# The order of GpSimd's work around the short convolution: two Q weight groups ahead of the first two taps

### What does this kernel compute?

```python
def short_gated_conv(b, c, h, w_conv, b_conv):
    u = c * h
    y = lax.conv_general_dilated(u, w_conv[:, None, :].astype(u.dtype), window_strides=(1,),
        padding=[(CONV_K - 1, 0)], dimension_numbers=("NWC", "WIO", "NWC"), feature_group_count=CONV_WIDTH)
    return b * (y + b_conv)
...
        xn = rms_norm(x, norm_mix_g[l])
        z = jnp.einsum("bsd,dc->bsc", xn, w_in[l])     # columns [B | C | h | q | k | v], 512 each
...
        y_conv = short_gated_conv(gb, gc, hh, conv_w[l], conv_b[l])
        y_attn = chunk_band_attention(q, k, v, q_norm_g[l], k_norm_g[l], rel_bias[l])
        y_mix = jnp.concatenate(
            [group_rms_norm(y_conv, conv_out_g[l], CONV_GROUP),
             group_rms_norm(y_attn, attn_out_g[l], HEAD_DIM)], axis=-1)
        x = x + jnp.einsum("bsc,cd->bsd", y_mix, w_out[l])
        xn = rms_norm(x, norm_mlp_g[l])
        hid = jnp.square(jax.nn.relu(jnp.einsum("bsd,df->bsf", xn, w_mlp_in[l])))
        x = x + jnp.einsum("bsf,fd->bsd", hid, w_mlp_out[l])
```

### Which lines change?

The low parts of groups 8 and 9 (both Q groups) are taken out of the loop that follows the first two convolution steps and put in front of these steps. The low parts of groups 10 and 11 (both V groups) stay behind them. Nothing else is touched.

```diff
             x_gain(3)
             for n in X_POOL[2:]:
                 x_gain(n)
-            for g in range(FIRST, W_Q):
+            for g in range(FIRST, W_V):
                 low(g)
 
             pool.wait_ge(s["conv_in"], 16)
             pool.wait_ge(s["u_done"], 1)
             tap(t0, u[:, :], cprm[:, CW2], ALU.mult)
             pool.wait_ge(s["tap_done"], 1)
             tap(t0, t0[:, :], cprm[:, CBIAS], ALU.add)
-            for g in range(W_Q, W_O):
+            for g in range(W_V, W_O):
                 low(g)
             pool.wait_ge(s["shift_in"], 64)
             pool.wait_ge(s["prev_in"], 32)
```

### What does the profiler show before the change?

How to read it: one execution, slowest core, us unless ns; L and a number is a source line. 1 busy time by engine, 2 the same in 40 slices (tenths; PEclk the granted TensorE clock), 3 DMA queues, 4 the chain that set the end, 5 groups by cost and what they waited for, 6 DMA issues and landing times.

```text
span 258.6 us, 2778 instructions; the slowest of 8 cores (241.0 to 258.6 us)
## 1 busy us (share of the span) xinstructions
PE 242.5 (94%) x1048; PEld 198.4 (77%) x1048; DVE 176.5 (68%) x191; ACT 145.8 (56%) x159; POOL 136.9 (53%) x64
## 2 busy tenths in 40 slices
PE   7698999999709999999999999999999999999994
PEld 7466887667507888889998877888888888888883
DVE  2556769789870554622773699989999976767622
ACT  3455894699700455626234386496757575757600
POOL 1215413448999900215600187369875479798840
PEclk9689999999965988888888888888888888888899
DMA  5999999999877711316485499999999999930002
GB/s 132 236 368 318 317 342 336 345 241 297 263 232 234 247 70 48 104 41 219 169 283 203 166 272 321 328 348 360 329 340 343 317 318 326 317 148 0 0 0 81
DMA packets 11748, 60.50 MB, mean 234 GB/s; under 512 B 1493, under 2 KB 1749, under 8 KB 5718
## 3 DMA queue, kind: packets, MB, share of 16 engines
q1 hardware_dynamic: 11590, 60.31, 71.2%
q10 hardware_dynamic: 144, 0.01, 0.0%
HBM read 59.26 MB, written 0.52 MB: 231 GB/s over the span
## 4 chain that ended last, share of the span: by engine, by line
PE 69%; ACT 8%; POOL 7%; DVE 6%; SPq 4%; DMA 3%; issue 2%; DVEq 0%; ACTq 0%
PE ps L931 20%; PE ps L932 19%; PE ps L933 19%; PE ps L1043 4%; DMA xraw<-xT 3%; ACT whi L444 3%; POOL wlo L396 3%; POOL t L400 3%; SPq L312 3%; PE ps L1023 2%; PE ps L1034 2%; DVE wlo L668 2%; ACT junk L468 2%; PE ps L1125 2%; ACT kS L444 1%
## 5 line engine op out<-in xcount | busy, mean ns | idle before, releaser
L396 POOL TENSOR_TENSOR wlo<-raw,whi 128x512 fp32r<-128x512 f32 (+1 forms) x37 | 92.6, 2514 | 84.5 <-ACT whi L444 84.5
L444 ACT ACTIVATE whi<-raw 128x2048 fp32r<-128x2048 f32 (+1 forms) x45 | 75.3, 1684 | 22.8 <-PE ps L933 16.5
L668 DVE TENSOR_TENSOR wlo<-raw,whi 128x1536 fp32r<-128x1536 f32 x36 | 70.8, 1976 | 17.1 <-ACT whi L444 16.9
L931 PE MATMUL ps<-whi,xhi 128*128 128x512 f32 x112 | 48.8, 436 | 11.7 <-POOL wlo L396 7.7
L932 PE MATMUL ps<-whi,xlo 128*128 128x512 f32 x112 | 47.3, 422 | 0.0
L933 PE MATMUL ps<-wlo,xhi 128*128 128x512 f32 x112 | 47.2, 422 | 0.0
L931 PEld LDWEIGHTS ps<-whi,xhi 128*128 128x128 f32 x112 | 23.3, 208 | 20.6 <-POOL wlo L396 8.1
L931 PE MATMUL ps<-whi,hT 128*128 128x512 f32 x64 | 28.1, 440 | 0.0
L931 PE MATMUL ps<-whi,hidT 128*128 128x512 f32 x64 | 27.9, 437 | 0.0
L932 PE MATMUL ps<-whi,hT 128*128 128x512 f32 x64 | 27.7, 433 | 0.0
L933 PEld LDWEIGHTS ps<-wlo,xhi 128*128 128x128 f32 x112 | 23.3, 208 | 5.2
(11 more groups left out here) (116 smaller groups left out, 348.9 us busy)
## 6 DMA issues: line engine op xcount, KB each, us to landing
raw<-w_all SPq DMA_DIRECT2D x37, 1024.0 KB, 7.6
raw_more<-w_all SPq DMA_DIRECT2D x9, 1024.0 KB, 8.0
bias<-bias SPq DMA_DIRECT2D x8, 320.0 KB, 3.1
raw<-w_all SPq DMA_DIRECT2D x8, 256.0 KB, 8.7
xback<-xtok SPq DMA_DIRECT2D x4, 512.0 KB, 14.2
xraw<-xT SPq DMA_DIRECT2D x3, 512.0 KB, 11.9
xraw<-xT SPq DMA_DIRECT2D x4, 256.0 KB, 7.6
cprm<-convp SPq DMA_DIRECT2D x1, 1024.0 KB, 8.3
```

Of the source, the lines that this page charges most:

```text
L396: nc.gpsimd.tensor_tensor(low_of(g)[:, j], raw_of(g)[:, j], whi[:, g % NHI, j].bitcast(F32), ALU.subtract).then_inc(s["lo_p"], 1)
L444: return act.activation(o, i, ACT.Copy, **kw)
L668: vec.tensor_tensor(low_of(g)[:, j], raw_of(g)[:, j], whi[:, g % NHI, j].bitcast(F32), ALU.subtract).then_inc(s["lo_v"], 1)
L931: mm(o, lhs(0, j), hi_, start=start and j == 0, stop=False)
```

### How fast was the old version?

| | |
|---|---|
| median of 3 runs | 262.07 us (260.99, 262.07, 262.37) |
| span of the profiled execution, slowest core | 258.6 us (8 cores: 241.0 to 258.6) |
| PE busy | 242.5 us, 94% |
| DVE busy | 176.5 us, 68% |
| ACT busy | 145.8 us, 56% |
| POOL busy | 136.9 us, 53% |
| HBM read | 59.26 MB, 231 GB/s over the span |

### What happened to the run time?

Change in run time: -7.6%.

| | before | after |
|---|---|---|
| median of 4 runs | 262.22 us (260.99 to 263.31) | 242.56 us (241.00, 242.47, 242.66, 252.87) |
| span of the profiled execution, slowest core | 258.6 us | 239.2 us |
| ratio to before, 95% interval | | 0.924 (0.918 to 0.931) |

The kernel became 7.6% faster, 19.7 us, nearly four times the 5.2 us that were forecast, and fell out of the range. The run of 252.87 us is left out of the ratio: in it cores 4 and 5 had a mean granted clock of 0.86 and 0.87, which is the very thing that this document is about.

What follows compares the result with a forecast made beforehand. TensorE was taken to bound the kernel. Of its resuming 7.2 us earlier, 5.9 stay at the fourth V tile, counted as 5.2 us with a possible low clock, so 262.22 us becomes 256.9 us, range 252.5 to 260.8.

Steps and rivals of the forecast that it cites:

- The step that failed: In the MLP and later stages, TensorE's granted clock of 0.81 most likely stays; no gain was counted for it.
- The case named for the other side: A shorter rest brings the 0.81 clock forward to about 65 us, giving 263.5 us; chance of slower 0.08.
- The wait itself: At the Q and V groups, TensorE resumes some 7.2 us earlier, then waits some 3.3 us for V's first low part.
- The size of the shift: At the fourth V tile, 5.9 of 7.2 us stay; 5.2 us counted after allowing for a low clock.
- a low clock after the second wait: In the V groups, matmuls may run at a low clock after TensorE's new wait; 0.7 us set aside.
- the second wait: After three V tiles, at 76.5 us, TensorE waits some 3.3 us for GpSimd's first V low part, near 79.8.

Runs made afterwards that it cites:

- a pause of 5.0 to 5.4 us: The kernel before with only group 8's low part moved in front of the two convolution steps, group 9's left behind them; 244.77, 245.76, 258.11 and 259.28 us.

### Why was the prediction right in its direction and wrong in its size?

**The main cause.** The forecast was 256.9 us (252.5 to 260.8), 5.2 less than before; measured were 242.6, 19.7 less. Most of the gain is TensorE's clock, not the wait that the change shortens. Before, TensorE paused 6.6 to 7.7 us on every core at about 70 us. Its granted clock fell to 0.50 of 2.4 GHz, came back to 1.00, and went to 0.81 on six of the eight cores, from between 84 and 88 us until about 248 us. After the change the pause is 3.0 us; on four cores (0, 2, 5 and 7, the slowest among them) the clock still falls to 0.50 for some 3 us and then is 1.00 and stays there, on the other four it does not fall at all. From the attention's first score matmul to the end, which the change does not touch, the slowest core needed 159.3 us before and 145.5 after: 13.8 of the 19.4 us between the profiled executions.

**What shows it.** With the changed kernel and only TensorE's long pause put back, the time was 261.6 us beside 261.4 for the kernel before. With the old kernel and its old order on GpSimd, but 32 unused matmuls in the pause, it was 244.3 us, and no core had 0.81. The two runs move the pause and GpSimd's order apart, and time and clock go with the pause. This is shown for the pause at this place and on one chip.

**The step that failed.** The prediction said that the 0.81 clock of the later stages most likely stays as well. So it treated 0.81 as a property of those stages, though the trace before held the counterexample: cores 2 and 3 ran the same stages at 1.00 and ended at 241.0 and 245.2 us while the others took 256.6 to 258.6. Its rows on the clock showed one core, and none of them lay between 84 and 90 us, where 0.81 sets in, 3 to 8 us after the return from 0.50. The case named for the other side, that a shorter rest brings 0.81 forward, has the sign wrong as well: less rest brought less of it, and 15 of 16 pairs of cores were without it. In the two of its eight runs in which a pair of cores did get 0.81, the changed kernel took 252.9 and 254.6 us, inside the range that was forecast.

**The wait itself.** Right nearly to the number: GpSimd's low parts of the Q groups end at 72.4 us (forecast 72.2), TensorE waits 3.0 us for the first V low part (forecast 3.3) and goes on at 80.05 (forecast 79.8), and the convolution ends at 89.4 (forecast 88 to 89) without holding up anything. VectorE's two back-to-back low parts, 3.41 us together, hold GpSimd's instruction at 5.0 us in both kernels.

**The size of the shift.** The prediction counted 5.2 us for it: TensorE comes 5.9 us earlier to the fourth tile of the first V group, less 0.7 for a low clock after the second wait. On a chip where neither kernel got 0.81 the changed one took 243.7 us and the old one 247.3: 3.5 us, with 1.8 to 5.7 as the interval, so this run alone does not rule out 5.2. The traces show two terms that were too favourable. The shift was read from a core that came back from the half clock late, 5.9 us after its wait; core 2 was back 3.5 us after it. Counted from the start of VectorE's two back-to-back low parts, which sets aside how late each core is, the fourth V tile began after 13.0 us on that core and 11.7 on core 2 before the change, and after 7.2 on the slowest core after it: 5.8 and 4.5 us earlier. And the second wait, of 3.0 us, is followed on the slowest core by some 8 matmuls at 0.427 us instead of 0.228, 1.6 us where 0.7 had been set aside.

**The sum.** With 3.5 us of shift, some 16 of the 19.7 us are left for the clock. That is the remainder and not a measurement of its own; the nearest ones are the 13.8 us behind the first score and the 17.6 us between the slowest core and core 2 of the same old execution. The clock's part hangs on the chip: on two others the old kernel took 247 us and had 0.81 in 2 of 104 pairs of cores. No median measured on any chip comes near the forecast of 256.9 us.

**What stays open.** Which event of pause and return tips a pair of cores (0 and 1, 2 and 3, and so on) into 0.81, which is counted here where the mean clock over the run is under 0.92. No run separates the pause from the fall to 0.50 and the return that follow it. The traces give a hint, no more: all six pairs with 0.81 in the traces of the old kernel and of the pause put back had both cores fall to 0.50 before; after the change one core of each pair did not fall. But both cores of the pair 2 and 3 of the old kernel, and of all four pairs in the trace with a pause of 5.0 to 5.4 us, fell and came back without it. A long pause is not sufficient (cores 2 and 3 of the old kernel paused 6.9 and 7.2 us and then ran at 1.00; on two chips nearly all cores did), nor strictly necessary (1 pair in 16 of the changed kernel had it, whose pause in the profile is 3.0 us). The counts only say how often, on a chip that is prone to it: 45 of 52 pairs in the old kernel, 35 of 48 with the pause put back, 4 of 16 with a pause of 5.0 to 5.4 us, 0 of 16 with the pause filled. Whether it must stand at this place was tried with pauses of 4.1 to 8.0 us ahead of the second block of rows of the V projection, but on chips where the old kernel hardly got 0.81 either; not settled. Nor is it known what makes a chip prone: each was used at another time, and no run tells the chip from the time.

### What carries over to other kernels?

A pause of several microseconds in the middle of dense matmuls can cost more afterwards than during it: here some 14 to 16 us later for a wait of 7.7. So read the granted clock of every core in short windows behind each long pause, and if one core runs the same stage faster at a higher clock, don't take the lower clock for the stage's own. Before believing a gain of this kind, time both kernels on more than one chip: the same pair of kernels differed by 19.7 us on one and by 3.5 us on another.

### What did the runs show of the hardware?

- A third level of TensorE's clock, 0.81, beside 1.00 and 0.50. It sets in 3 to 8 us after the return to 1.00 (12 cores of two traces) and is held for 158 to 164 us; then the clock is back at 1.00 while TensorE is still at work. With it the score matmuls took 335 ns where they take 309, the MLP's 433 where they take 389.
- It is granted by pairs of cores, never to one core of a pair alone in the runs here. In the two traces the two cores of a pair went to it within 0.5 us of each other, each counted from the start of its own span. One pair with it sets the time of the whole kernel (252.87 us with one pair, the other six cores at 234 to 241).
- It differed from chip to chip: 45 of 52 pairs on one and 0 of 52 on another, for the same kernel. The chips were used at different times.
- Unused matmuls in a pause made this kernel 17 us faster on the chip where 0.81 was frequent, though they shorten no wait.
